# Longer product pieces and undivided score runs in the first stage of a hybrid encoder block

## The edit

In each tile the first bank's product is cut into two pieces of four chunks instead of four pieces of two. The second pair of score heads of step a follows `rows_out` directly, and the second pair of step b follows the first directly. The third bank's chunks 0 to 3 are one piece, ahead of the transposes of step a's last head and of the next tile's first half. What each engine computes, and the order on the other engines, stays the same.

```diff
--- before.py
+++ after.py
@@ -640,21 +640,18 @@
                     pe.transpose(score[1][:, 0:NGAIN - KC], gain_more[:, :], ident[0:NGAIN - KC, 0:NGAIN - KC]).then_inc(more_turned, 1)
                 if t == 2:
                     pe.wait_ge(more_ready, 1)
-                product(t, 0, (0, 1))
+                product(t, 0, range(0, 4))
                 scores(a, (0, 1))
                 rows_out(a - 1)
-                product(t, 0, (2, 3))
                 scores(a, (2, 3))
-                product(t, 0, (4, 5))
+                product(t, 0, range(4, 8))
                 scores(b, (0, 1))
-                product(t, 0, (6, 7))
                 scores(b, (2, 3))
                 product(t, 1, range(KC))
                 transposes(a, (0, 1, 2))
-                product(t, 2, (0, 1))
+                product(t, 2, range(0, 4))
                 transposes(a, (3,))
                 x_columns(t + 1, 0)
-                product(t, 2, (2, 3))
                 transposes(b, (0, 1))
                 attend(a)
                 x_columns(t + 1, 1)
```

## The program it belongs to

```python
h = rms_norm(x, norm_mix_g[i])
z = h @ w_in[i]                       # 1024 -> 512 (q) | 128 + 128 (k, v) | 416 (latents)
ya = window_gqa(qa, ka, va, sink[i], rel_bias)
# in window_gqa: 8 heads, 2 key groups, blocks of 128 queries against 3 blocks of 128 keys
s = jnp.einsum('bnqhgd,bnkhd->bnhgqk', qb, kb) * scale + bias
m = jnp.maximum(jnp.max(s, axis=-1, keepdims=True), sink_l)
e = jnp.exp(s - m)
denom = jnp.sum(e, axis=-1, keepdims=True) + jnp.exp(sink_l - m)
o = jnp.einsum('bnhgqk,bnkhd->bnqhgd', e / denom, vb)
...
yb = mla(...)                         # latent attention, output projection,
x = x + y @ w_out[i]                  # 16 routed experts, per-layer embedding
```

## Where the time went without the edit

| | before |
|---|---|
| time, median of 3 | 1153.78 us (1149.15 to 1156.48) |
| profiled execution | 1149.14 us, span 1147.4 us |
| PE busy | 1044.1 us (91%) |
| DVE busy | 750.0 us (65%) |
| ACT busy | 716.2 us (62%) |

### One profiled run, no edit

How to read it: one execution, slowest core, us unless ns; L and a number is a source line. 1 busy time by engine, 2 the same in 40 slices (tenths; PEclk the granted TensorE clock), 3 DMA queues, 4 the chain that set the end, 5 groups by cost and what they waited for, 6 DMA issues and landing times. The chain is left out here.

```text
span 1147.4 us, 16411 instructions
## 1 busy us (share of the span) xinstructions
PE 1044.1 (91%) x5660; PEld 879.2 (77%) x5660; DVE 750.0 (65%) x1217; ACT 716.2 (62%) x1269; POOL 239.2 (21%) x579
## 2 busy tenths in 40 slices
PE   7999998667999999997999947899999999997996
PEld 5888886465888878786788835778888888876885
DVE  5366556446677777783845468368988989872454
ACT  6576656346777777773733235367787877873665
POOL 3643342221211212100000036021212212120000
PEclk9999999779999999999999969999999999999999
DMA  8300100010000000001987248369999999976222
GB/s 283 111 25 32 33 11 10 19 51 2 1 1 20 1 0 18 1 19 50 356 293 257 92 165 287 131 255 378 404 388 390 400 385 406 386 220 222 74 74 92
DMA packets 49132, 181.91 MB, mean 159 GB/s; under 512 B 6870, under 2 KB 17145, under 8 KB 36770
## 3 DMA queue, kind: packets, MB, share of 16 engines
q1 hardware_dynamic: 41648, 159.86, 36.5%
q0 software_dynamic: 4752, 16.78, 5.8%
q10 hardware_dynamic: 2658, 4.31, 1.0%
HBM read 151.56 MB, written 31.47 MB: 160 GB/s over the span
## 5 line engine op out<-in xcount | busy, mean ns | idle before, releaser
L2463 DVE TENSOR_TENSOR ex_w_lo<-ex_raw,ex_w_hi 128x2048 fp32r<-128x2048 f32 x91 | 203.1, 2286 | 21.9 <-ACT ex_w_hi L2389 21.9
L2389 ACT ACTIVATE ex_w_hi<-ex_raw 128x2048 fp32r<-128x2048 f32 x91 | 169.2, 1911 | 10.8 <-PE ex_gp L2324 7.2
L1492 DVE TENSOR_TENSOR la_pt_lo<-la_turned,la_pt_hi 128x512 fp32r<-128x512 f32 x128 | 82.4, 685 | 25.0 <-ACT la_pt_hi L1333 24.4
L1333 ACT ACTIVATE la_pt_hi<-la_turned 128x512 fp32r<-128x512 f32 x128 | 70.8, 595 | 42.0 <-PE la_turned L1212 41.0
L1325 ACT ACTIVATE la_probs<-la_score,la_nm 128x1024 f32<-128x1024 f32 x64 | 71.7, 1120 | 14.0 <-DVE la_nm L1486 13.9
L1484 DVE TENSOR_REDUCE la_mx<-la_score 128x1 f32<-128x1024 f32 x64 | 77.7, 1215 | 3.3 <-PE la_score L1203 3.3
L1212 PE MATMUL la_turned<-ident,la_probs 128*128 128x128 f32 x512 | 69.6, 275 | 8.0 <-ACT la_probs L1325 4.0
L1212 PEld LDWEIGHTS la_turned<-ident,la_probs 128*128 128x128 f32 x512 | 58.3, 141 | 20.2 <-DVE la_qk_lo L1479 6.5
L573 PE MATMUL mx_prod<-mx_w_hi,mx_xT_hi 128*128 128x512 f32 (+2 forms) x192 | 69.9, 364 | 3.9 <-DVE mx_w_lo L905 3.9
L2286 POOL DMA_INDIRECT x_acc<-ex_o,tokens x15 | 44.8, 2989 | 135.5 <-ACT ex_o L2409 135.5
L574 PE MATMUL mx_prod<-mx_w_lo,mx_xT_hi 128*128 128x512 f32 (+2 forms) x192 | 66.1, 344 | 0.0
(11 more groups left out here) (349 smaller groups left out, 2942.9 us busy)
## 6 DMA issues: line engine op xcount, KB each, us to landing
ex_raw<-in_w_e_gate_dram SPq DMA_DIRECT2D x32, 1024.0 KB, 13.2
ex_raw<-in_w_e_up_dram SPq DMA_DIRECT2D x32, 1024.0 KB, 14.6
ex_raw<-in_w_e_down_dram SPq DMA_DIRECT2D x32, 1024.0 KB, 12.1
mx_rows<-in_x_dram SPq DMA_DIRECT2D x8, 512.0 KB, 3.8
op_rows<-y SPq DMA_DIRECT2D x8, 512.0 KB, 4.5
ex_raw<-in_w_out_dram SPq DMA_DIRECT2D x16, 256.0 KB, 6.3
op_res<-in_x_dram SPq DMA_DIRECT2D x8, 512.0 KB, 9.0
x_acc<-op_xo SPq DMA_DIRECT2D x8, 512.0 KB, 6.2
```

The costliest lines, as they stand in the source:

```text
L1333: act.activation(pt_hi[:, g % 2, 4 * b:4 * b + 4, j * P:(j + 1) * P], bank(u, b, last)[:, :].rearrange("p (k q) -> p k q", k=4), ACT.Copy) ...
L1492: dve.tensor_tensor(here(pt_lo), bank(u, b, last)[:, :].rearrange("p (k q) -> p k q", k=4), view32(here(pt_hi)), ALU.subtract).then_inc(lo ...
L2389: act.activation(w_hi[:, u, :], slots.raw(u, e), ACT.Copy).then_inc(hi_ready[u], 1)
L2463: dve.tensor_tensor(w_lo[:, u, :], slots.raw(u, e), view32(w_hi[:, u, :]), ALU.subtract).then_inc(lo_ready[u], 1)
```

## Timing with the edit

Slower: a run takes 0.94% more time than it did.

| | before | changed |
|---|---|---|
| time, median | 1153.8 us (1149.15 to 1156.48) | 1164.45 us (1162.93 to 1166.97) |
| ratio to before | 1 | 1.0094, 95% interval 1.0073 to 1.0116 |
| profiled execution | 1149.14 us, span 1147.4 us | 1162.93 us, span 1161.2 us |
| DVE busy | 750.0 us | 750.6 us |
| ACT busy | 716.2 us | 716.0 us |

The change makes the kernel 10.65 us slower, 0.9%. The forecast was 1160 us.

What follows compares the result with a forecast made beforehand. TensorE was taken to set the pace, busy 19.58 of 20 us. Score waits of 7.3 us less 0.7 us of saved restarts gave 6.6 us more, forecast as 1160 us, range 1154 to 1167 us.

Steps and rivals of the forecast that it cites:

- The main cause: Score heads, both steps of a tile: TensorE waits for VectorE to empty two score banks, 7.3 us slower in six tiles.
- the third bank's term: Third bank's product, each tile: one restart fewer, about 0.08 us each, 0.7 us saved in eight tiles.
- the sum: Score waits less saved restarts, 7.3 - 0.7 = 6.6 us slower, all on TensorE's path.
- the first step: First step of a tile, four output transposes between its head pairs: 0.40 us longer, read from the stage's tail.
- The size per tile: Score heads of both steps in the six tiles with scores: together 1.2 us lost a tile.
- the waits of the transposes for column banks: Transposes in the first stage's loop: their waits should shift by tenths of a microsecond either way.
- The way to the other side: TensorE's 0.42 us idle in 20 absorbed, VectorE releasing score banks sooner than in the tail: time stays about 1153 us.

## Review

### Why the prediction was nearly right

The forecast was 1160 us, 6 us slower, and the measured time is 1164.45 us, 10.65 us slower. The main cause is as forecast, and its size too. The 4 us between forecast and measurement come from two other places: the third bank's term had the wrong sign, which makes 2.4 us, and the end of the stage, which was not in the sum, took 1.4 to 2.6 us more.

**The main cause: TensorE waits for VectorE to empty the two score banks.** A score head takes TensorE 0.35 us, and VectorE's read of it 0.48; from the start of a head to the next use of its bank it is 1.28 us. With two banks, the third head waits for the first to be read. Before, two chunks of the product, 1.4 us, stood between a step's two pairs and hid this; the change takes the filler away in both steps of a tile. The prediction read the price from the end of the same stage, which already runs heads that way: 0.40 us for the first step, whose wait is partly covered by four transposes, and 0.82 us for the second, 7.3 us in six tiles. The changed loop shows the first step 0.46 us longer and the second step's eight matmuls at 2.21 us against 1.41, 0.80 us more, and the stretch with the scores 7.0 us longer in sum (59.25 against 52.21 us). With this part of the change alone (the first bank's pieces and the scores in the new order, the third bank in the old) the kernel took 1162.45 us, a ratio to before of 1.0071. When VectorE read only 128 of the 384 columns, the changed loop's stretch fell from 9.97 to 9.21 us a tile, 4.6 us in all, while the same shortening left the old loop at 8.80. So the length of VectorE's read, and not the order on TensorE by itself, sets most of the price, which shows the cause.

**The size per tile was right within tenths, for partly other reasons.** Predicted were 1.22 us a tile; a full tile lost 1.17, since one restart of the first bank's product behind the transposes also went, 0.09 us. The last tile lost 1.52, because there VectorE begins its read 1.01 us after the first head instead of 0.66, and tile 2, whose heads are narrower, 0.85.

**The third bank: the step that failed.** The prediction counted 0.7 us saved by one restart less per tile, and put the waits of the transposes for column banks at tenths either way, left out of the sum. The restart is saved, but the waits go one way: the long piece pushes step a's last transposes back to just in front of the ones that need its column bank. TensorE waits 0.56 us for VectorE there in tile 4, and the third bank's stretch grows by 0.22 us in a full tile, 0.55 in tile 2, 1.7 us in all. In tile 1, which has no scores yet, no saving shows either: from its first product to that of the next tile it is 14.46 us before and 14.47 changed. With only the third bank's first two pieces joined the kernel took 1156.21 us, a ratio of 1.0020. The term is +1.7 us, not -0.7.

**The end of the stage was not in the sum.** Its instructions are unchanged, and it took 40.3 and 39.1 us in two traces before and 41.7 in both of the changed kernel, 1.4 to 2.6 us more, with the granted clock at 0.75 and 0.78 in its second half against 0.81 and 0.89. With the same length of read, every kernel with a part of the new order in its loop had a longer end than the kernel in the old order, and more of the half clock. That the clock goes with it is measured; why it is granted otherwise was not settled, so this part has no shown cause.

The sum of what was measured is 7.0 + 1.7 + 1.4 to 2.6 = 10.1 to 11.3 us, around the 10.65 of the medians. The first product of the output projection, which comes behind the latent attention, starts 10.6 us later in one pair of traces (549.2 to 559.8) and 11.0 in the other (549.8 to 560.8): the attention in between gives nothing back. The profiled spans differ by more, 13.8 us, since the traced run of before was the fastest of its kind; its part behind that point was 598.2 us of 1147.4, against 602.5 in the second trace of before and 601.4 in the changed kernel.

**The way to the other side did not open.** The prediction held it possible that the 0.42 us in 20 in which TensorE idled before would absorb the waits and leave the time at 1153 us. They absorbed nothing. Most of TensorE's waits in the loop before, 1.5 us in five of 0.3, are for the output bank ahead of a tile's last product with the values, and the changed kernel has the same 1.5 us there.

The Trainium skill, "Perfetto Trace Analysis", section "Matmuls" under "Optimizing Tensor Performance", says that independent groups should rotate through different banks so that one's evacuation overlaps the next one's matmuls. This case agrees, and shows that rotation alone is not enough: two banks do rotate here, but four heads in a row took 2.21 us instead of 1.41, since the evacuation of 0.48 us and the handovers around it are longer than one head. The same page, section "Optimization Strategy", says that a gap that repeats on the engine that should be saturated can mean too little buffer space. The 22 waits for score banks in the changed loop are such a gap; whether a third score bank would close it was not tried.

### What to carry to other kernels

Work that stands between two uses of a small ring of buffers is filler, not fragmentation: before you merge pieces, write down when the slot that the next instruction needs comes free, counting handovers as well as the reader's busy time (here 1.28 us from a head's start to the next use of its bank, of which the read is 0.48). A tail or a prologue that already runs in the proposed order gives the price of a step to about a tenth of a microsecond (here 0.40 and 0.82 us read from it, 0.46 and 0.80 measured). Make the same list for every other ring that the moved pieces pass, also where the change seems to touch only the order of products.

### What was not expected of the hardware

In the last tile VectorE starts its first read 1.01 us after the first score matmul, in the other full tiles 0.66 us later. It does so in both kernels. Before, first score and first read:

```profile
166.70 0.33 PE L592 MATMUL mx_score<-mx_ka_hi,mx_qa 128*128 128x384 f32 x1
...
167.71 0.56 DVE L948 CUSTOM_DVE_ANT_0 mx_s<-mx_score,mx_bias 128x384 f32<-128x384 f32 x1 [1.94 <-PE mx_score L593]
```

Changed:

```profile
175.58 0.34 PE L592 MATMUL mx_score<-mx_ka_hi,mx_qa 128*128 128x384 f32 x1
...
176.59 0.56 DVE L945 CUSTOM_DVE_ANT_0 mx_s<-mx_score,mx_bias 128x384 f32<-128x384 f32 x1 [3.33 <-PE mx_score L593]
```

Before, the delay was hidden under the product piece; in the changed kernel it lengthens the tile by 0.35 us (10.32 against 9.97), and again in its second trace (10.31). With the shorter read the delay was not there, in either order (0.66 us to the first read, and 9.22 us in the changed kernel's last tile, as in the other full ones). VectorE had nothing running, and its wait is put down to the score matmul; what holds it is not shown.

The same instructions of the stage's end took 39.1 to 42.6 us in the six traces with the whole read, with a granted clock between 0.89 and 0.69 in the second half, and 37.7 and 39.8 us in the two with the shorter read, at 0.86 and 0.64. Two traces of one and the same kernel, the one before, are 1.2 us apart. So a difference of 1 to 2 us between two kernels can lie in a stretch whose instructions neither of them has changed.
